# Filter spectra made inside the hyena iterations, and one block in place of four phases

**Profile.** One profiled execution on the slowest core, in us unless ns is written; L12 is line 12 of the kernel. 1 busy time (PEld: TensorE's weight loads), 2 busy tenths in 40 slices (PEclk: granted clock), 3 DMA queues, 4 the chain that ended last, 5 costly groups with the idle time before them and its releaser, 6 DMA issues. The chain is left out here.

```text
span 1260.6 us, 13619 instructions; the slowest of 8 cores (1223.3 to 1260.6 us)
## 1 busy us (share of the span) xinstructions
PE 1142.4 (91%) x5034; PEld 843.0 (67%) x5034; DVE 771.0 (61%) x1221; ACT 399.9 (32%) x594; POOL 403.7 (32%) x268
## 2 busy tenths in 40 slices
PE   6877773799999999999979999999999999998887
PEld 1222331468888888888867878787877777777433
DVE  5279878844874676476682565464637474747434
ACT  3365545643442434243341212121122222222010
POOL 0165765501010110110100444343535363636400
PEclk9898887888888999999998998888899999999899
DMA  9697444001001101101101303131313131213930
GB/s 229 211 314 254 150 171 132 17 17 34 17 18 38 38 22 38 34 17 38 38 22 47 86 32 102 36 100 38 87 35 100 40 99 45 94 53 96 303 104 34
DMA packets 41903, 106.61 MB, mean 85 GB/s; under 512 B 5608, under 2 KB 10154, under 8 KB 40686
## 3 DMA queue, kind: packets, MB, share of 16 engines
q1 hardware_dynamic: 33502, 79.53, 20.4%
q0 software_dynamic: 5120, 16.78, 4.7%
q10 hardware_dynamic: 3216, 9.44, 2.3%
HBM read 85.94 MB, written 19.80 MB: 84 GB/s over the span
## 5 line engine op out<-in xcount | busy, mean ns | idle before, releaser
L122 PE MATMUL banks<-buffer,buffer 128*128 128x512 f32 (+1 forms) x1920 | 433.8, 388 | 5.6 <-PEq L2002 3.0
L122 PEld LDWEIGHTS banks<-buffer,buffer 128*128 128x128 f32 x1920 | 353.7, 199 | 81.6 <-issue 14.6
L122 PE MATMUL b_pj<-buffer,buffer 128*128 128x512 f32 (+2 forms) x1296 | 297.3, 389 | 26.0 <-DVE buffer L1236 26.0
L122 PEld LDWEIGHTS b_pj<-buffer,buffer 128*128 128x128 f32 (+1 forms) x1296 | 229.9, 193 | 78.4 <-issue 29.1
L1690 DVE SCALAR_TENSOR_TENSOR buffer<-banks,buffer,buffer 128x504 f32<-128x504 f32 (+1 forms) x72 | 51.3, 712 | 188.4 <-ACT buffer L1605 187.7
L745 POOL TENSOR_TENSOR buffer<-buffer,buffer 128x1024 fp32r<-128x1024 f32 x20 | 49.5, 2474 | 332.0 <-ACT buffer L955 331.9
L1605 ACT ACTIVATE buffer<-banks,buffer 128x512 f32<-128x512 f32 (+1 forms) x72 | 54.1, 752 | 284.8 <-PE banks L122 284.8
L1115 DVE SCALAR_TENSOR_TENSOR buffer<-b_pj,buffer,buffer 128x504 f32<-128x504 f32 (+2 forms) x52 | 35.5, 682 | 130.1 <-ACT buffer L969 129.7
L1788 POOL TENSOR_TENSOR buffer<-buffer,buffer 128x1024 fp32r<-128x1024 f32 x31 | 74.9, 2416 | 122.4 <-ACT buffer L1590 121.7
L969 ACT ACTIVATE buffer<-b_pj,buffer 128x512 f32<-128x512 f32 (+1 forms) x52 | 37.9, 728 | 205.9 <-PE b_pj L122 170.9
L354 PE MATMUL a_g_ps<-buffer,buffer 128*128 128x512 f32 x144 | 79.8, 705 | 22.2 <-POOL buffer L597 17.2
(11 more groups left out here) (194 smaller groups left out, 1430.2 us busy)
## 6 DMA issues: line engine op xcount, KB each, us to landing
buffer<-in_w_in SPq DMA_DIRECT2D x52, 512.0 KB, 3.9
scratch_f_spec<-buffer SPq DMA_DIRECT2D x16, 1024.0 KB, 4.6
buffer<-in_ada_w SPq DMA_DIRECT2D x8, 1024.0 KB, 10.6
buffer<-in_x_t SPq DMA_DIRECT2D x4, 2048.0 KB, 12.9
buffer<-in_w_out ACTq DMA_DIRECT2D x8, 1024.0 KB, 17.6
buffer<-in_filt_w SPq DMA_DIRECT2D x18, 256.0 KB, 5.0
buffer<-in_ada_w SPq DMA_DIRECT2D x8, 512.0 KB, 9.9
buffer<-in_ctx_t SPq DMA_DIRECT2D x1, 1024.0 KB, 12.4
```

Of the source, the lines that this page charges most:

```text
L122: ins = pe.matmul(out, w[:, a, k], x[b][:, k, at:at + width], start=(k == 0 and n == 0), stop=(k == KT - 1 and n == 2))
```

**Starting point.**

| | us |
|---|---|
| median of 3 timed runs | 1265.3 (1249.6 to 1318.8) |
| span of the profiled execution, slowest core (core 4) | 1260.6 |
| span of the other cores | 1223.3 to 1254.2 |
| PE busy on core 4 | 1142.4 (91%) |
| DVE / ACT / POOL busy | 771.0 / 399.9 / 403.7 |
| HBM traffic read / written | 85.9 MB / 19.8 MB |

**Task.**

```python
p_x = (rmsnorm(x, norm_w) * (1 + scale_x) + shift_x) @ w_in     # scale, shift, gate = silu(c) @ ada_w + ada_b
y_s = ssd_mixer(p_x[SSD part], grid_row_conv, ...)              # bidirectional state-space part, 128-token chunks
# hyena part
x0, x1, v = split(grid_row_conv(p_x[hyena part]))
h = sin(fr * (feats @ w1 + b1)); h = sin(fr * (h @ w2 + b2)); h = sin(fr * (h @ w3 + b3))
h_f, h_b = split((h @ w4)) * exp(-t * deltas)                   # 2048 lags, 1024 channels, two directions
U = rfft(x1 * v, 2L);  F = rfft(concat(h_f, 0, flip(h_b[1:])), 2L)
y_h = x0 * (irfft(U * F)[:L] + x1 * v * skip)
ys = rmsnorm(y_s * silu(z_s)) * gw_s;  yh = rmsnorm(y_h * silu(z_h)) * gw_h
out = rmsnorm(x + gate_x * (concat(ys, yh) @ w_out)) * final_norm_w
```

**Modification.** The four phases become one block with one set of semaphores and no barrier between parts. The DRAM array of spectra and its indirect loads are gone. Each core places the transformed token blocks in ring order (`keep_turn`, by eight register values) rather than the spectra. The filter spectra of a channel tile are made inside its hyena iteration: three chunks of three lag slots, each with six tap products of 128x128, 6 exponentials of 128x128 for the window, a weighting, a fold, and then six groups of two transform products of 128x384 whose results ScalarE and VectorE put together in `F`. At the opening, x is loaded, squared, normalised and split one quarter of the tokens (512) after the other, with each quarter's step-size product and first tile projection right behind it; the step-size product of the latent tokens has both halves of its weights side by side (64 columns, 16 products per quarter, before 24). The gate's weighted sums run on VectorE in tiles 2 to 5 of the state-space part. The projections of the first hyena tile run inside the last state-space tile. At the end, w_out is loaded by column pieces, the normalisation weights are applied to both parts in the last iteration, and the last two hyena results are not sent through DRAM. Small constants come in four packed arrays.

```diff
--- before.py
+++ after.py
-PHASES = (filters_and_modulation, ssd, hyena_and_output)
-SCRATCH = {
-    "f_spec": [KT, NB, P, 4 * P],
...
-            def segment(f):
-                i = segment_of(f)
-                a, b = spec[:, (f - 1) % 3], spec[:, f % 3]
-                dve.wait_ge(S["g_done"], 2 * f + 2)
-                after(dve, f_out[i % 2], 16 * (i // 2))
-                for k, (n, op) in enumerate(((1, ALU.subtract), (0, ALU.add), (3, ALU.add), (2, ALU.subtract))):
-                    def tiles(u):
-                        return u.rearrange("p (c n) -> p c n", n=P)
-                    done.start(dve.tensor_tensor(fs[:, i % 2, :, k], tiles(a[:, k]), tiles(b[:, n]), op), "f_done")
...
-            def load_spectra(ct):
-                rows = t["f_spec"].rearrange("c b p n -> (c b p) n")
-                for i in range(NB):
-                    at = bass.IndirectOffsetOnAxis(ap=ring[:, NB * ct + i:NB * ct + i + 1], axis=0)
-                    pool.indirect_dma_start(F[:, i].rearrange("p t c -> p (t c)"), None, rows, at).then_inc(S["f_in"], 16)
...
+            for k in range(5):
+                load_ada(k)
+            load_x(0)
+            for k in range(5, KT):
+                load_ada(k)
+            sp.dma_start(w_dt_raw, t["w_dt"]).then_inc(S["w_dt_in"], 16)
+            load_weights(0)
+            for q in FIRST[1:]:
+                load_x(q)
...
+                    if 1 <= k <= 4:
+                        load_gate(2 * k - 2)
+                        load_gate(2 * k - 1)
+                    if k == 5:
+                        sp.wait_ge(S["gate_step"], KT - 1)
+                        sp.dma_start(gate_row, t["gate_b"]).then_inc(S["gate_b_in"], 16)
...
+            def project_first(q):
+                out = take((0, q))
+                for i, k in enumerate(K_ORDER):
+                    for n, (a, b) in enumerate(((0, 0), (1, 0), (0, 1))):
+                        ins = pe.matmul(out, weights(0)[:, a, k], x_parts[b][:, k, q * BANK:(q + 1) * BANK], start=(i == 0 and n == 0), stop=(i == KT - 1 and n == 2))
+                ins.then_inc(S["mm"], 1)
+            def project_dt(q):
+                out = take(("dt", q))
...
+                pe.wait_ge(S["dt_split"], 1)
+                for i, k in enumerate(K_ORDER):
+                    pe.wait_ge(S["lo_done"], KT * q + i + 1)
+                    for n, part in enumerate(x_parts):
+                        ins = pe.matmul(out[0:2 * W2], w_dt[:, k], part[:, k, q * BANK:(q + 1) * BANK], start=(i == 0 and n == 0), stop=(i == KT - 1 and n == 1))
+                ins.then_inc(S["mm"], 1)
...
+            pe.wait_ge(S["net_in"], 64)
+            net_layer(0)
+            pe.wait_ge(S["silu_c"], 1)
+            modulation(0)
+            modulation(1)
+            net_layer(1)
+            modulation(2)
+            modulation(3)
+            net_layer(2)
+            modulation(4)
+            pe.wait_ge(S["p_step"], 2)
+            square_sums(FIRST[0])
+            for k in range(5, KT):
+                modulation(k)
+            pe.wait_ge(S["consts_in"], 32)
+            spread(FIRST[0])
+            columns()
+            pe.wait_ge(S["ssd_in"], 32)
+            for i, q in enumerate(FIRST):
                 project_dt(q)
+                if i + 1 < len(FIRST):
+                    square_sums(FIRST[i + 1])
+                if q == CTX_Q:
+                    project((0, q))
+                else:
+                    pe.wait_ge(S["w_split"], 1)
+                    project_first(q)
+                if i + 1 < len(FIRST):
+                    spread(FIRST[i + 1])
             project((0, OWN_Q))
...
+                def own_or_hyena(q):
+                    if more:
+                        project((k, q))
+                    else:
+                        project_hyena((0, X1, q))
...
+            def take_taps(ct, i):
+                pe.wait_ge(S["w4_in"], 16 * (CHUNKS * ct + i + 1))
+                if ct == 0 and i == 0:
+                    pe.wait_ge(S["tr_used"], len(GROUPS) * N)
+                elif i == 0:
+                    pe.wait_ge(S["turn_kept"], 2 * QUARTERS * ct)
+                after(pe, S["taps_done"], CHUNKS * ct + i)
+                chunk = CHUNKS - 1 - i
+                for m in range(CHUNK_SLOTS):
+                    lags = slice((CHUNK_SLOTS * chunk + m) * P, (CHUNK_SLOTS * chunk + m + 1) * P)
+                    for side in range(2):
+                        rows = slice(FW * side, FW * side + FW)
+                        ins = pe.matmul(tr[:, side, m * P:(m + 1) * P], hT[rows, lags], w4[rows, m], start=True, stop=True)
+                ins.then_inc(S["taps_mm"], 1)
...
+            def transform_filter(ct, g):
+                half, chunk = group_of(g)
+                use = ("group", ct, g)
+                if ct == 0 and g == 0:
+                    pe.wait_ge(S["tables_in"], 32)
+                pe.wait_ge(S["sd_done"], 2 * (CHUNKS * ct + CHUNKS - chunk))
+                wait_pair(use)
+                for n, part in enumerate((half, 1 - half)):
+                    ins = pe.matmul(pair(use)[:, n, 0:CHUNK_LAGS], fwd[:, 2 * half + n], sd[:, chunk, part], start=True, stop=True)
+                ins.then_inc(S["dft_mm"], 1)
...
+            take_taps(0, 0)
+            outputs(N - 1)
+            project_hyena((0, V, 0))
+            take_taps(0, 1)
+            project_hyena((0, V, 1))
+            take_taps(0, 2)
+            project_hyena((0, V, 2))
+            turn(0, 0)
+            transform_filter(0, 0)
+            project_hyena((0, V, 3))
+            for g in range(1, GROUPS_F):
+                transform_filter(0, g)
+            turn(0, 1)
+            turn(0, 2)
+            for ct in range(1, KT):
+                project_hyena((ct, X1, 0))
+                turn(ct - 1, 3)
+                project_hyena((ct, X1, 1))
+                transform(ct - 1, 0)
+                project_hyena((ct, X1, 2))
+                transform(ct - 1, 1)
+                take_taps(ct, 0)
+                project_hyena((ct, X1, 3))
+                take_taps(ct, 1)
+                project_hyena((ct - 1, X0, 0))
+                transform(ct - 1, 2)
+                take_taps(ct, 2)
+                transform(ct - 1, 3)
+                project_hyena((ct, V, 0))
+                transform_filter(ct, 0)
+                project_hyena((ct, V, 1))
+                turn(ct, 0)
+                transform_filter(ct, 1)
+                project_hyena((ct, V, 2))
+                transform_filter(ct, 2)
+                transform_filter(ct, 3)
+                project_hyena((ct, V, 3))
+                transform_filter(ct, 4)
+                project_hyena((ct - 1, ZH, 0))
+                back(ct - 1)
+                transform_filter(ct, 5)
+                turn(ct, 1)
+                turn(ct, 2)
...
+            turn(KT - 1, 3)
+            project_hyena((KT - 1, X0, 0))
+            transform(KT - 1, 0)
+            transform(KT - 1, 1)
+            project_hyena((KT - 1, ZH, 0))
+            transform(KT - 1, 2)
+            transform(KT - 1, 3)
+            pe.wait_ge(S["yg_s"], 1)
+            pe.wait_ge(w_out_in[0], 16 * 4)
+            ssd_output(1)
+            ssd_output(0)
+            back(KT - 1)
+            pe.wait_ge(S["yg_h"], 1)
+            pe.wait_ge(w_out_in[1], 16 * 4)
+            hyena_output(0)
+            square_totals(0)
+            square_totals(1)
+            pe.wait_ge(S["ms_done"], 2)
+            hyena_output(1)
...
+            def windows(ct, i):
+                act.wait_ge(S["deltas_in"], 16 * (ct + 1))
+                if i == 0:
+                    after(act, S["sd_done"], 2 * CHUNKS * ct)
+                else:
+                    act.wait_ge(S["taps_done"], CHUNKS * ct + i)
+                chunk = CHUNKS - 1 - i
+                for m in range(CHUNK_SLOTS):
+                    for side in range(2):
+                        col = 2 * (CHUNK_SLOTS * chunk + m) + side
+                        act.activation(win[:, side, m * P:(m + 1) * P], deltas, ACT.Exp, scale=expo[:, col:col + 1]).then_inc(S["win_done"], 1)
+            def keep_turn(ct, q):
+                i = QUARTERS * ct + q
+                act.wait_ge(S["turn_mm"], i + 1)
+                if ct:
+                    wait_transformed(act, ("round", ct - 1, ROUNDS - 1))
+                src = tr[:, q % 2].rearrange("p (s b c) -> p s b c", s=2, b=2)
+                for n in range(2):
+                    act.activation(uT[:, :, bass.ds(places[2 * q + n], 1)], src[:, :, n:n + 1], ACT.Copy).then_inc(S["turn_kept"], 1)
+            def keep_later_slots(ct, g):
+                half, chunk = group_of(g)
+                use = ("group", ct, g)
+                first, end = CHUNK_SLOTS * chunk, CHUNK_SLOTS * (chunk + 1)
+                skipped = 1 if first == 0 else 0
+                wait_transformed(act, use)
+                after(act, S["y_done"], 2 * (ct - 1) + half + 1 if ct else 0)
```

(99 more changed lines are left out.)

1894 lines of the change are left out of this document (858 added, 1036 removed).

**Estimate beforehand.** From the end of the opening on, TensorE was taken to bound the kernel. 1260 - 134 + 100 + 15 - 14 - 8 = 1219 us, put at 1215 us, with 8 in 10 between 1165 and 1260.

**After the run.** Change in run time: +4.1%.

The changed kernel took a median of 1313.9 us (1304.8 to 1373.6, 5 executions) against 1267.8 us (1249.6 to 1335.5, 5 executions) of the kernel before. As single cores lose time to a lower granted clock in many executions, the ratio (1.041, interval 1.025 to 1.058) is taken over the quick executions of each kernel, and beside the medians this study compares the span of the fastest core over all executions of a kernel, which repeats better (1254.0 to 1259.0 us in six executions of one kernel that took 1262.8 to 1400.3; in single executions of the kernel before even that core needed 1251.8 or 1265.8). It is 1273.4 us changed, and 1219.9, 1215.6 and 1217.1 us before, in the three sets of executions taken beside the experiments.

A forecast was written before the change was run, and what follows sets the result against it.

The forecast's parts named there:

- 134 us less in the opening: Opening: spectra products leave; step sizes and first tile through at about 136 us, where the kernel before is at about 270.
- 115 us more in the hyena iterations: Hyena part: transforms (72 to 80 us) and taps (22 to 30) return to a full TensorE, +100 us, and +15 for waits.
- 22 us less at the boundaries: Boundaries: some 14 us fall away before the hyena part, and about 8 us at the output.
- at the end (-8 and +14.0): Output: the forecast was that about 8 us fall away there.
- the 14 of the barrier: Before the hyena part, where TensorE does 2.16 us in 5 at clock 0.61: some 14 us fall away.
- a quarter of the tokens to cost VectorE's own work, 16 to 18 us: Opening: five scalings of 1.09 us, five low parts of 0.99, about as much again; 16 to 18 us by estimate.
- the first quarter ready at about 60 us: Opening: about 70 us of loading modulation weights and x, with the first quarter ready at about 60 us.
- it has four parts: Opening: after loading, four quarters follow at VectorE's pace, each some 16 to 18 us.
- The extra waits: Hyena part: +15 us, since ScalarE and then VectorE must carry away each group of two products.
- The way to the other side: Hyena: filter chain outlasts an iteration's projections, TensorE waits 8 to 10 us more in each of eight; about 1285 us.

**Why the prediction was wrong.**

The prediction was 1215 us and faster, from 1260: 134 us less in the opening, 115 us more in the hyena iterations, 22 us less at the boundaries. The kernel became 4% slower.

**Main cause of the outcome.** About as much TensorE work as left the opening came back in the hyena part, but only where it arrived did it count in full. It left a phase in which TensorE had waits, and there 99.6 us less work shortened the opening by 57.5 us, as TensorE's idle time rose by 42.1. It went to iterations in which TensorE has next to no idle time (busy 60.27 of 62.38 us), and one of them grew from 62.4 to 74.5 us. With the filter work left out of seven of the eight iterations, an iteration took 62.7 us and the fastest core 1200.4 us, where the changed kernel needs 1273.4 and the kernel before 1215.6 to 1219.9. So this work costs 73 us in seven iterations, more than the whole loss; were it free there, the change would be a gain of 15 to 20 us. With all work in and the order of the opening and the end mended, the fastest core took 1224.4 us, 49.0 less than the changed kernel: both halves of the account are needed.

Between core 6 of the kernel before (span 1224.1 us) and core 2 of the changed one (1275.2 us), which both had the full clock in the hyena iterations, the change cost 51.1 us where the prediction's terms add up to 41 saved, a miss of 92. Of it 76.5 lie in the opening (-134 forecast, -57.5 measured) and 22.0 at the end (-8 and +14.0); the stretch between came out 6.4 us better than forecast (+101, which is 100 and 15 less the 14 of the barrier, and +94.6).

**The opening, forecast as -134 us: the step that failed.** It gave -57.5 to -59.5. The prediction took a quarter of the tokens to cost VectorE's own work, 16 to 18 us. (Its own five scalings of 1.09 us, five low parts of 0.99, and as much again make 20.8; and 60 us plus four quarters of 16 to 18 make 124 to 132, not its 136.) VectorE's work was not far off, 16.1 us in one part of the changed kernel, but that part took 35.9: the parts take 28 to 36 us, as each passes a ring through all engines: sums on TensorE, roots on GpSimd, spread on TensorE behind the last part's product, split on GpSimd, VectorE and ScalarE, step sizes on TensorE. That the order and not the work makes most of this was shown by changing the order alone. With the sums, roots and spread one part ahead the fastest core gained 19.4 us and a part took 29 to 31 us. With the first convolution steps behind the split too, the network's inputs loaded first and the last weight tiles split early, a part took 24 to 28 us, the softplus input came at 199.2 us and not at 242.6, and the fastest core gained 49.0 us. TensorE's work in the opening and its mean clock stayed (125.5 and 123.1 us, 0.76 and 0.75); its idle time fell from 111.6 to 75.4 us.

Two more terms of the sum were off. It had the first quarter ready at about 60 us; its first product came at 82.5 us. TensorE waited 23.2 us for small arrays behind the weights, and loading these first brought 13.8 us. And it has four parts, while the kernel has five: the context tokens are one of their own, with 19.8 us from its first step-size product (182.9 us) to that of the next part. The first tile was through at 217.7 us, and not at 136: 22.5 us from the late start, 19.8 from the fifth part, 39.4 from the four others. What stays of a part in the mended order, 24 to 28 us against 16 to 18, wasn't taken apart further; ScalarE still waits 5.8 to 6.3 us in it for a spread behind the first tile's product.

**The hyena part, forecast as +100 us of work and +15 us of waits: the work about right.** At a clock of 1.00 the iteration grew by 12.1 us, 11.2 of them TensorE's work; the six full iterations grew by 71.6 us, 68.3 of them work, which would be some 95 in eight (an estimate). The extra waits that were added on top, 15 us, are about 1 us an iteration. Waits can't be priced apart from the work: with the transform products cut to 32 of 384 columns TensorE's work fell by 4.7 us an iteration, the time by only 2.3 us, and its idle time rose by 2.4; with the carriers of ScalarE and VectorE thin as well only 0.8 us more came off, so these were not the limit.

**The boundaries, forecast as -22 us: did not show.** From the softplus input to the first hyena result TensorE was idle for 21.8 us, before for 19.6, so nothing of 14 us fell away. The stretch is 23.1 us longer; with the filter work done for the first tile only it is still 13.9 us longer (477.5 against 463.6 us), about one tile's filter work. A wait of 7.5 us ahead of the first v projection for the split of its weights stands near where the barrier stood. From the seventh hyena result to the end the changed kernel takes 14.0 us more, with 12.1 us more idle time of TensorE: it waited 4.2 and 14.5 us for the last weight tiles. With these split early it waited 8.6 to 12.8 us for other engines, and the fastest core gained 6.5 us. A barrier's idle time is in part the time of work that has to come in any case.

**The way to the other side** was named as TensorE waiting 8 to 10 us more in each iteration behind the chain of taps, folds and carriers, with 1285 us. The kernel did come out on that side, at 1313.9 us, but not so: idle time grew by 1 us an iteration, and the missing part lay in the opening and at the end.

**What to carry to other kernels.**

Work that moves into a stage is priced by the idle time of the engine in that stage, and the time won where it leaves is what ends last there without it, not its length: here TensorE lost 99.6 us of work in the opening and 57.5 us came off, and all of it was paid in the iterations. A pipeline by parts is only as quick as the ring of waits that one part closes through the in-order engines; add the latencies once around the ring, with the place of each instruction in its engine's order and for every part there is, before you divide the work by the busiest engine. Two kernels are to be compared by stages on cores whose granted clock is the same: on the slowest cores six iterations seemed to cost 55.5 us, at equal clock they cost 71.6. And a wait that is taken away is worth only its distance to the next one: 18.7 us of waits gave 6.5, and 4.7 us of products gave 2.3.

**What the hardware showed that was not expected.**

Products with 32 columns are hardly cheaper by the column: 26 recorded f32 products of 128x384 took 9.5 us in an iteration (491 ns on average), 25 with 32 columns 3.6 us (261 ns), a twelfth of the columns for 38% of the time.

VectorE is slower beside GpSimd. One line of the opening runs 20 times on VectorE, over 128x512 with two inputs in SBUF. The 12 without a GpSimd instruction recorded beside them took 0.74 us each; of the 8 with one, three took 2.83 to 2.87 us, three 1.75, and two 0.75. Both engines in order of time, changed kernel, opening (start, duration, instruction):

```profile
147.44 0.74 DVE L1646 SCALAR_TENSOR_TENSOR buffer<-buffer,buffer,buffer 128x512 f32<-128x512 f32 x1
149.79 3.62 POOL L616 TENSOR_TENSOR buffer<-buffer,buffer 128x1024 f32<-128x1024 f32 x1 [3.28 <-ACT buffer L1202]
149.82 0.75 DVE L1646 SCALAR_TENSOR_TENSOR buffer<-buffer,buffer,buffer 128x512 f32<-128x512 f32 x1
...
151.09 2.87 DVE L1646 SCALAR_TENSOR_TENSOR buffer<-buffer,buffer,buffer 128x512 f32<-128x512 f32 x1
```

VectorE's instruction at 149.82 starts together with GpSimd's and is not slowed. The recorded spans of GpSimd are rough, so which part of its 3.62 us collides can't be read, and no run took GpSimd's work away to show the cause. The Trainium skill, page "GPSIMD Engine Reference", section "1. Specifications", says that GpSimd shares its SBUF interfaces with VectorE and contends with VectorE instructions that have two SBUF inputs. The trace agrees, with a factor of up to 3.9 for one instruction. The 1.09 us for a scaling that the prediction used is a mean over 20 that took 0.74 to 1.79 us each in the kernel before.
